# A hybrid attention layer on eight cores: first weights loaded in two parts, constants and bias rows earlier, query copies ahead of a value split

### What does this kernel compute?

```python
SEQ, D_MODEL, HEAD_DIM, H_A, H_B, G_B = 512, 1024, 64, 8, 8, 2
...
def hybrid_layer(x, c, w_in, w_out, cmp_pe, cmp_w1, cmp_w2, w_ada, b_ada, ln_g, ln_b, rel_bias):
    B, S, _ = x.shape
    shift, scl, gate = jnp.split(c @ w_ada + b_ada, 3, axis=-1)
    h = x * (1 + scl[:, None]) + shift[:, None]
    qa, ka, va, za, qb, kvb, gb, zb = jnp.split(h @ w_in, IN_OFFSETS, axis=-1)
    heads = lambda t, n: t.reshape(B, S, n, HEAD_DIM).transpose(0, 2, 1, 3)
    qscale = HEAD_DIM ** -0.5
    o_a = dilated_attention(heads(qa, H_A) * qscale, heads(ka, H_A), heads(va, H_A), rel_bias[:, :H_A].T)
    o_a = o_a.transpose(0, 2, 1, 3).reshape(B, S, D_A)
    q_b = (heads(qb, H_B) * qscale).reshape(B, G_B, R_B, S, HEAD_DIM)
    k_c, v_c, k_s, v_s, k_w, v_w = [heads(t, G_B) for t in jnp.split(kvb, 6, axis=-1)]
    kc = compress(k_c, cmp_pe[0], cmp_w1[0], cmp_w2[0])
    vc = compress(v_c, cmp_pe[1], cmp_w1[1], cmp_w2[1])
    tbl_b = rel_bias[:, H_A:].T.reshape(G_B, R_B, N_BUCKETS)
    o_b = nsa_attention(q_b, kc, vc, k_s, v_s, k_w, v_w, jax.nn.sigmoid(gb), tbl_b)
    o_b = o_b.reshape(B, H_B, S, HEAD_DIM).transpose(0, 2, 1, 3).reshape(B, S, D_B)
    y = jnp.concatenate([o_a * jax.nn.silu(za), o_b * jax.nn.silu(zb)], axis=-1) @ w_out
    return layer_norm(ALPHA * x + (1 + gate[:, None]) * y, ln_g, ln_b)

def setup_inputs(seed: int = 0) -> dict:
    key = jax.random.key(seed)
    ks = jax.random.split(key, 12)
    f32 = jnp.float32
    col_scale = jnp.concatenate([
        jnp.ones(2 * D_A, f32), jnp.full((D_A,), BETA, f32), jnp.ones(D_A + D_B, f32),
        jnp.tile(jnp.repeat(jnp.array([1.0, BETA], f32), D_KV_B), 3),
        jnp.ones(3 * H_B + D_B, f32)])
    return {
        'x': jax.random.normal(ks[0], (BATCH, SEQ, D_MODEL), f32),
        'c': jax.random.normal(ks[1], (BATCH, D_MODEL), f32),
        'w_in': jax.random.normal(ks[2], (DEPTH, D_MODEL, D_IN), f32) * D_MODEL ** -0.5 * col_scale,
        'w_out': jax.random.normal(ks[3], (DEPTH, D_MIX, D_MODEL), f32) * D_MIX ** -0.5 * BETA,
        'cmp_pe': 0.02 * jax.random.normal(ks[4], (DEPTH, 2, CMP_LEN, HEAD_DIM), f32),
        'cmp_w1': jax.random.normal(ks[5], (DEPTH, 2, CMP_LEN * HEAD_DIM, CMP_HIDDEN), f32) * (CMP_LEN * HEAD_DIM) ** -0.5,
        'cmp_w2': jax.random.normal(ks[6], (DEPTH, 2, CMP_HIDDEN, HEAD_DIM), f32) * CMP_HIDDEN ** -0.5,
        'w_ada': jax.random.normal(ks[7], (DEPTH, D_MODEL, 3 * D_MODEL), f32) * 0.1 * D_MODEL ** -0.5,
        'b_ada': 0.01 * jax.random.normal(ks[8], (DEPTH, 3 * D_MODEL), f32),
        'ln_g': 1.0 + 0.01 * jax.random.normal(ks[9], (DEPTH, D_MODEL), f32),
        'ln_b': 0.01 * jax.random.normal(ks[10], (DEPTH, D_MODEL), f32),
        'rel_bias': 0.1 * jax.random.normal(ks[11], (N_BUCKETS, H_TOT), f32),
    }
```

### What does the change do?

- ScalarE issues the load of the bias constants ahead of that of the columns.
- Piece f 0 is loaded in two parts, columns 256 to 768 (values) and then 0 to 256 (keys), and `split_hi` of it becomes two activations, each behind its part. TensorE does the four value products of hi x hi behind the first, the two key products behind the second.
- TensorE makes the bias rows ahead of 9 warm-up products (13 before); then it waits for `ada(0, 1)` and does 5 more. VectorE copies the bias rows between `ada(0, 0)` and `ada(0, 1)`, not behind both.
- On ScalarE `split_hi(VA[1])` moves behind the copies of the queries, on VectorE `split_lo(VA[1])` behind the low part of the queries and `keys_whole(1)`.
- `bias_copy(1)` on ScalarE moves from unit 6 to unit 5.

```diff
--- before.py
+++ after.py
@@ -58,7 +58,7 @@
 IN_KT = 5
 NHI = 5
 PAIRS = 8
-WARM = 3, 13, 0
+WARM = 3, 9, 5
 
 SIDES = (0, 320), (320, 512)
 
@@ -223,6 +223,7 @@
             return ps[:, 512 * b + a:512 * b + a + n]
 
         T_BANK, OB_BANK, S_BANK = 0, 1, 2
+        F_KEYS, F_VALUES = (0, 256), (256, 768)
         F_KA, F_VA, F_BANKS = (1, 0), (4, 5, 2, 3), (4, 5, 2, 3, 1, 0)
         QT_BANK, Q_BANK, VA_BANK = 0, 7, (4, 6, 7, 5)
         HID_BANK, HT_BANK, C2_BANK = 1, 6, 5
@@ -244,7 +245,7 @@
         hi_set, lo_dve, lo_pool, w_used, plain_used = (sem(n) for n in ("hi_set", "lo_dve", "lo_pool", "w_used", "plain_used"))
         p1_done, ka_done, ka_set, v_ev, k_hi, k_lo = (
             sem(n) for n in ("p1_done", "ka_done", "ka_set", "v_ev", "k_hi", "k_lo"))
-        f_done, f_act, f_dve = sem("f_done"), sem("f_act"), sem("f_dve")
+        f_in, f_hi, f_done, f_act, f_dve = (sem(n) for n in ("f_in", "f_hi", "f_done", "f_act", "f_dve"))
         bt_set, w1_used = sem("bt_set"), sem("w1_used")
         q_done, yq_set, qt_done, qd_his, qd_los = (sem(n) for n in ("q_done", "yq_set", "qt_done", "qd_his", "qd_los"))
         gb_done, gb_exp, g_set = (sem(n) for n in ("gb_done", "gb_exp", "g_set"))
@@ -396,6 +397,12 @@
             def load(n):
                 if n >= EARLY + NRAW:
                     raw_free(sp, n - NRAW)
+                if STREAM[n] == ("f", 0):
+                    a, b = F_VALUES
+                    sp.dma_start(slot(n)[:, a:b], stream[n][:, a:b]).then_inc(f_in, 16)
+                    a, b = F_KEYS
+                    sp.dma_start(slot(n)[:, a:b], stream[n][:, a:b]).then_inc(landing(n), 16)
+                    return
                 cols_of = slice(0, widths.get(STREAM[n][0], 4 * P if STREAM[n] == ("va", 0) else PC))
                 sp.dma_start(slot(n)[:, cols_of], stream[n][:, cols_of]).then_inc(landing(n), 16)
 
@@ -480,8 +487,8 @@
 
         @block.scalar
         def _(act):
+            act.dma_start(pt[0:N_B + 2, 0:TROW + 16], consts).then_inc(consts_in, 16)
             act.dma_start(cols[:, :], cols_in).then_inc(small_in, 16)
-            act.dma_start(pt[0:N_B + 2, 0:TROW + 16], consts).then_inc(consts_in, 16)
 
             def split_hi(n):
                 src = landed(act, SPLIT[n])
@@ -560,7 +567,13 @@
                 scaled(h_full[:, SEQ * (k % 2):SEQ * (k % 2) + SEQ], src, k).then_inc(hf_set, 1)
 
             h_rounded(0)
-            split_hi(F[0])
+            at = PLACE["f", 0]
+            w = slice(*F_VALUES)
+            act.wait_ge(f_in, 16)
+            nc.scalar.activation(part(0, F[0])[:, w], slot(at)[:, w], ACT.Copy).then_inc(f_hi, 1)
+            w = slice(*F_KEYS)
+            act.wait_ge(landing(at), 16)
+            nc.scalar.activation(part(0, F[0])[:, w], slot(at)[:, w], ACT.Copy).then_inc(hi_set, 1)
             h_whole(0)
             split_hi(P1[0])
             for nth in range(0, 6, 2):
@@ -580,10 +593,10 @@
             split_hi(KA[1])
             bias_rows(act, 0)
             split_hi(VA[0])
-            split_hi(VA[1])
             queries_y()
             queries_hi(0)
             queries_hi(1)
+            split_hi(VA[1])
             act.wait_ge(gb_done, 1)
             nc.scalar.activation(eg, bank(OB_BANK, 0, 24), ACT.Exp, scale=-1.0).then_inc(gb_exp, 1)
             bias_copy(0)
@@ -607,7 +620,7 @@
                     split_hi(n)
                 if i == 1:
                     bias_rows(act, 1)
-                if i == 6:
+                if i == 5:
                     bias_copy(1)
 
             act.wait_ge(z_done, 1)
@@ -666,9 +679,9 @@
                                         hhv[:, k, :].bitcast(F32), ALU.subtract).then_inc(hl_set, 1)
 
             ada(0, 0)
-            ada(0, 1)
             dve.wait_ge(row_mm, 1)
             nc.vector.tensor_copy(trow, ps[0:16, 0:TROW]).then_inc(row_set, 1)
+            ada(0, 1)
             split_lo(F[0])
             h_rest(0)
             split_lo(P1[0])
@@ -719,12 +732,11 @@
             blocks_of(1)
             keys_whole(0)
             split_lo(VA[0])
-            split_lo(VA[1])
-
             dve.wait_ge(qd_his, 2)
             low(q_lo[:, :].rearrange("p (r t) -> p r t", r=4), half_pairs(bank(QT_BANK), 0),
                 q_hi[:, :].rearrange("p (r t) -> p r t", r=4), -HD ** -0.5).then_inc(qd_los, 1)
             keys_whole(1)
+            split_lo(VA[1])
 
             dve.wait_ge(gb_exp, 1)
             link(nc.vector.tensor_scalar(eg, eg, 1.0, None, ALU.add))
@@ -908,11 +920,11 @@
             for half in range(2):
                 mm(bank(C_BANK + half), ones[0:1, :], c_row[:, 512 * half:512 * half + 512], start=True, stop=True)\
                     .then_inc(c_mm, 1)
-            warm_up(WARM[1])
-
             pe.wait_ge(consts_in, 16)
             mm(ps[0:16, 0:512], rel, onehot[:, 0:512], start=True, stop=True)
             mm(ps[0:16, 512:TROW], rel, onehot[:, 512:TROW], start=True, stop=True).then_inc(row_mm, 1)
+            warm_up(WARM[1])
+            pe.wait_ge(ada_set, 2)
             warm_up(WARM[2])
 
             def key_value_products(b, n, k, which_w, which_h, start, stop):
@@ -947,15 +959,20 @@
                         pe.wait_ge(hl_set, k + 1)
                     yield which_w, which_h
 
-            for which_w, which_h in step(F[0], 0):
-                for b in F_BANKS:
-                    first = not which_w and not which_h
-                    if first and b == 1:
-
-                        pe.wait_ge(row_set, 1)
-                    ins = first_products(b, which_w, which_h, first)
-                    if which_h:
-                        ins.then_inc(f_done, 1)
+            pe.wait_ge(hh_set, 1)
+            pe.wait_ge(f_hi, 1)
+            for b in F_VA:
+                first_products(b, 0, 0, True)
+            pe.wait_ge(hi_set, F[0] + 1)
+            pe.wait_ge(row_set, 1)
+            for b in F_BANKS[NT:]:
+                first_products(b, 0, 0, True)
+            lo_wait(pe, F[0])
+            for b in F_BANKS:
+                first_products(b, 1, 0, False)
+            pe.wait_ge(hl_set, 1)
+            for b in F_BANKS:
+                first_products(b, 0, 1, False).then_inc(f_done, 1)
             for k in range(KT - 1):
                 for which_w, which_h in step(P1[k], k):
                     for b in (6, 7, *F_BANKS) if k == 0 else P1_BANKS:
```

### Where does the old version spend its time?

One profiled execution on the slowest core, in us unless ns is written; L12 is line 12 of the kernel. 1 busy time (PEld: TensorE's weight loads), 2 busy tenths in 40 slices (PEclk: granted clock), 3 DMA queues, 4 the chain that ended last, 5 costly groups with the idle time before them and its releaser, 6 DMA issues.

```text
span 155.8 us, 2355 instructions; the slowest of 8 cores (152.5 to 155.8 us)
## 1 busy us (share of the span) xinstructions
PE 146.6 (94%) x892; PEld 104.9 (67%) x892; DVE 95.4 (61%) x172; ACT 57.0 (37%) x91; POOL 12.8 (8%) x22
## 2 busy tenths in 40 slices
PE   6996999999999999999999999999998999999940
PEld 4494787888888888885367776868754554475730
DVE  0055498888868667497162424639969857462364
ACT  3306365346435435900150552503249342244000
POOL 6100000000000000000210150191000000000000
PEclk9999699999999999999999999999999999999995
DMA  5799999999999999999963999999999999950001
GB/s 46 229 235 341 323 349 340 252 345 368 288 287 317 328 352 340 352 276 290 337 237 56 332 283 289 276 306 345 351 313 369 334 320 386 349 108 4 0 0 67
DMA packets 13363, 41.76 MB, mean 268 GB/s; under 512 B 1652, under 2 KB 2164, under 8 KB 13352
## 3 DMA queue, kind: packets, MB, share of 16 engines
q1 hardware_dynamic: 12596, 40.39, 81.4%
q10 hardware_dynamic: 756, 1.22, 3.3%
HBM read 41.31 MB, written 0.30 MB: 267 GB/s over the span
## 4 chain that ended last, share of the span: by engine, by line
PE 84%; DMA 7%; ACT 3%; DVE 2%; SPq 1%; issue 1%; DVEq 0%
PE ps L928 21%; PE ps L998 9%; PE ps L924 7%; DMA before_kt<-in_stream 7%; PE ps L890 7%; PE ps L892 6%; PE ps L891 6%; PE ps L1254 4%; PE ps L1142 4%; PE ps L1089 3%; PE ps L935 3%; PE ps L1106 2%; PE ps L1067 2%; PE ps L1118 1%; ACT tb L495 1%; PE ps L937 1%
## 5 line engine op out<-in xcount | busy, mean ns | idle before, releaser
L490 ACT ACTIVATE w_hi<-raw 128x1024 fp32r<-128x1024 f32 (+2 forms) x11 | 11.1, 1011 | 13.5 <-DMA raw<-in_stream 13.5
L642 DVE TENSOR_TENSOR raw_lo<-raw,w_hi 128x1024 fp32r<-128x1024 f32 (+2 forms) x9 | 11.6, 1292 | 7.2 <-ACT w_hi L490 7.1
L757 DVE CUSTOM_DVE_ANT_0 lg<-ps,tb 128x512 f32<-128x512 f32 x12 | 8.2, 689 | 10.9 <-PE ps L1067 7.0
L998 PE MATMUL ps<-raw,ho 128*64 128x512 f32 x64 | 14.8, 599 | 0.0
L504 ACT ACTIVATE lg<-lg,small 128x512 f32<-128x512 f32 x12 | 8.7, 724 | 16.6 <-DVE small L757 16.6
L928 PE MATMUL ps<-h_lo,w_hi 128*128 128x512 f32 x48 | 13.4, 393 | 0.0
L928 PE MATMUL ps<-h_hi,w_hi 128*128 128x512 f32 x48 | 12.6, 393 | 0.0
L890 PE MATMUL ps<-w_hi,h_hi 128*128 128x512 f32 x28 | 11.4, 409 | 0.0
L892 PE MATMUL ps<-w_hi,h_lo 128*128 128x512 f32 x28 | 11.0, 391 | 0.0
L891 PE MATMUL ps<-raw_lo,h_hi 128*128 128x512 f32 x28 | 10.9, 390 | 0.0
L546 ACT ACTIVATE h_hi<-raw,small 128x512 fp32r<-128x512 f32 x6 | 4.9, 819 | 15.8 <-DVE small L653 13.1
(11 more groups left out here) (190 smaller groups left out, 269.3 us busy)
## 6 DMA issues: line engine op xcount, KB each, us to landing
raw<-in_stream SPq DMA_DIRECT2D x61, 512.0 KB, 13.3
raw<-in_stream SPq DMA_DIRECT2D x7, 256.0 KB, 16.8
before_kt<-in_stream SPq DMA_DIRECT2D x3, 512.0 KB, 9.2
tb<-in_stream SPq DMA_DIRECT2D x3, 512.0 KB, 13.5
tb<-bias_rows ACTq DMA_DIRECT2D x4, 272.0 KB, 10.5
raw<-in_stream SPq DMA_DIRECT2D x2, 448.0 KB, 10.6
before_kt<-in_stream SPq DMA_DIRECT2D x1, 384.0 KB, 11.0
before_kt<-in_stream SPq DMA_DIRECT2D x1, 256.0 KB, 9.7
```

What stands on the lines that cost most here:

```text
L490: nc.scalar.activation(part(0, n)[:, w], src[:, w], ACT.Copy).then_inc(hi_set, 1)
L642: nc.vector.tensor_tensor(part(1, n)[:, w], src[:, w], part(0, n)[:, w].bitcast(F32), ALU.subtract)\
L998: ins = mm(bank(b)[OWN * half:OWN * half + OWN, :], HO[:, k, :], piece[:, 512 * half:512 * half + 512], start=k == 0, stop=k == KT - 1)
```

### How fast was the old version?

| what | value |
|---|---|
| times of two runs | 175.27 and 157.78 us, median 166.53 us |
| the profiled execution: its own time | 157.59 us |
| its span on the slowest core (core 1) | 155.8 us |
| spans of the 8 cores | 152.5 to 155.8 us |
| PE busy | 146.6 us, 94% of the span |
| DVE, ACT, POOL busy | 61%, 37%, 8% |
| granted TensorE clock, mean by core | 0.976 (core 1), 0.991 to 0.995 (the others) |
| warm-up products, L902 | 13 of them from 6.70 us to 12.03 us |
| share of the chain that ended last | PE 84%, DMA 7% (`before_kt`), ACT 3%, DVE 2% |

### What happened to the run time?

The edit saved 1.1% of the run time.

The changed kernel takes 155.88 us (median of 18 runs, lowest 155.26) against 157.96 us for the kernel before (17 runs). Executions in which a die ran at a lower clock (about 175 us), or that took over 1.5% longer than the fastest of the same kernel, are in these medians but not in the ratio of the two, which is 0.9891 with a 95% interval of 0.9859 to 0.9924. The change makes the kernel about 1.1% or 1.7 us faster. The profiled executions have spans of 155.8 us before and 153.7 us after on their slowest cores.

A forecast was written before the change was run, and what follows sets the result against it. The prediction took TensorE as the bound, started by a load and ScalarE's split. Start 0.3 plus clock 1.7 made 2.0 us, of which 1.0 stays; with 0.5 late, 1.5 us off 157.7 gives 156.2 us, range 154.9 to 157.6.

The forecast's parts named there:

- The start held by the warm-ups: Before TensorE's first products: five new warm-ups wait for the second modulation product, end near 14.2 us; start gains about 0.3 us.
- The clock kept by filling TensorE's idle time: Ahead of the first products: warm-ups fill 1.21 us of idle time, the clock holds, 1.7 us gained in the first piece.
- The gain given back from 2.0 to 1.0 us at the second block: Second block waits for h_hi, estimated near 24.8 us (25.94 before), so about 1.0 of 2.0 us stays.
- The late bias copy: Late in the kernel: the 1.9 us copy fits ScalarE's idle time, TensorE's 0.53 us wait for hidden rows goes; 0.5 us.
- The queries' reordering: At the queries' copies: gives nothing, as TensorE doesn't wait there.
- The two-part load of the first weights: At the start: with the values' 512 columns loaded and split first, that split ends near 13.7 us instead of 14.36 us.
- The way to a slower kernel: Smaller loads and later value split hold TensorE up; 6 us more at half speed costs 3 us: 161 us; chance 0.04.

### Why was the prediction right, and which of its steps missed?

The forecast was 156.2 us, 1.5 us less than 157.7 us, and within 2%; measured were 155.88 us and a ratio of 0.9891 [0.9859, 0.9924], 1.7 us. The size came out, but only part of the reasoning did, and the largest part of the gain has a cause that the forecast didn't have.

The main cause of the gain is the exchange of ScalarE's two small loads at the very start, constants ahead of columns. Done alone on the kernel before, it gave 0.9922 [0.9883, 0.9961]; all changes at the start together gave 0.9935 [0.9896, 0.9974]; the changed kernel with only this exchange undone was back at 0.9984 [0.995, 1.0017], which is no clean measure, as TensorE there also waited 0.6 to 3.5 us for the constants. With the columns first, a core moved 79 to 203 GB/s from 3 to 5 us in five profiles, with the constants first 249 to 352 GB/s in five. That isn't idle time of the DMA engines: the profile's busy share there is 0.86 or more with the columns first, on all but three of 40 cores (0.52 to 0.63), and 0.77 or more with the constants first.

With the constants first the second modulation product, which waits for the second of the large pieces (asc 0), began at 8.86 to 9.36 us in the kernel before with the exchange alone, against 8.75 to 11.26 us without it, and the first weights' split at 12.51 us at the latest instead of 13.52 us (up to 14.65 us in other profiles of kernels with the old order and the old place of the bias rows). The forecast didn't name this exchange at all. Why a core moves more with this order was not shown. The Trainium skill (DMA: Bandwidth & Descriptors, "Issuing engines are not separate DMA queues") says that transfers of all issuing engines run on the same 16 DMA engines and interleave there. The trace agrees that the small loads share with the stream: whichever of the two came second landed late, the constants, 79 KB issued near 1.2 us, only at 7.4 to 10.3 us in the changed kernel with the columns first.

The time counts the slowest of eight cores, and the forecast was read from one core, the slowest of the profile, as if all were like it. That core's start was no usual one: the first weights' split began between 10.87 and 13.52 us on the eight cores, and only this core lost its clock. The median core span went from 154.0 to 153.5 us, the slowest from 155.8 to 153.7 us, in one execution of each. Over many executions the changed kernel with the first weights loaded in one part, which is as fast as the whole change, shows the same: on its chip the median core went from 153.8 to 153.2 us, the slowest from 155.4 to 153.7 us. That the late cores gain most isn't so on every chip, though. The exchange of the loads alone was measured on one where the kernel before had more cores with a fallen clock (21 of 120, not 7 of 136), and there the median core gained 1.1 us and the slowest 1.3 us.

- The start held by the warm-ups: the forecast had first products near 14.2 us, since five warm-ups stand ahead of them. Right: 14.29 us on the slowest core, 14.22 us in the median, though the weights were split by 12.5 to 13.1 us. Its reason, a wait for the second modulation product near 12.1 us, was off: on the slowest core that product was over at 10.8 us, and the 14 warm-ups from 8.7 to 14.5 us ran without a gap. The median core before had begun at 13.54 us, so the usual core starts 0.7 us later than before.
- The clock kept by filling TensorE's idle time, worth 1.7 us: right for the core that it was read from, where the 18 products of the first piece took 5.8 us before and 4.2 us after, but missed as the main cause. In 24 cores of three profiles with the old start 6 fell to 0.50 (1.2 GHz) behind a wait of 1.2 to 2.4 us for the weights. None fell in the profile with five warm-ups added to the kernel before, nor in that with the exchange of the loads alone, where no warm-up was added. Over all executions the warm-ups do hold the clock: with five added to the kernel before, none of 96 cores had a mean clock below 0.985, the mark of such a fall, against 7 of 136 without them, and with the exchange alone 4 of 88 still had, against 21 of 120. But filling alone gave 0.9977 [0.9947, 1.0006], which isn't told from no change, since on the late core the weights stay late (first products at up to 15.64 us) and the median core's first products come 0.6 us later. A clock that doesn't fall brings little while the first loads land late. The Trainium skill (TensorE: Matmul & The Clock Gate, "HAM oscillation — how this bites in real kernels") says that a wait for DMA can put the engine back to the low clock. The traces agree, in that a fall to 0.50 followed a wait for loaded weights here.
- The gain given back from 2.0 to 1.0 us at the second block: missed. `h_hi` of that block was estimated at 24.8 us and came at 24.14 us, and the block began at 24.19 us instead of 25.99 us, 1.80 us earlier; at the query projection it was still 1.79 us (72.02 to 70.23). VectorE's two modulation products for that block began at 19.60 and 21.94 us, each 1.80 us earlier than before (21.40 and 23.74 us), and neither waited for a load, as the estimate had assumed. On the median core, which had lost no clock before, the second block began 0.2 us later than before (24.10 for 23.87 us).
- The late bias copy, 0.5 us: right. Moved alone, it gave 0.9965 [0.9931, 0.9999], and TensorE's wait of 0.52 us for the hidden rows was gone on all 8 cores; over the runs both the median and the slowest core gained 0.6 us.
- The queries' reordering, worth nothing: missed. Alone it gave 0.9969 [0.994, 0.9998], just told from no change. TensorE doesn't wait there on the core that the forecast read, but on another it waited 0.65 us, and on one core of another profile 2.0 us, with the clock at 0.50 behind it. ScalarE stood waiting for a load that the queries' copies didn't need.
- The two-part load of the first weights: the forecast took it to save 0.7 us that the warm-ups then hide. Right in that it brings nothing: with one part the kernel was at 0.9901 [0.9871, 0.9931], as fast as the whole change.
- The way to a slower kernel, a longer time at half clock, didn't come about: no core of the changed kernel was below 1.00 between 12 and 24 us.

The parts add up, as far as intervals of 0.3% to 0.4% on each can tell: 0.65% for the start, 0.35% for the late copy and 0.31% for the queries make 1.3%, against the 1.1% measured for the whole. The exchange of the loads alone has 0.78%, so nothing that could be measured is left to the warm-ups, the earlier bias rows and the load in two parts together. That the forecast's sum was near the time is partly luck: it was too high in what the warm-ups bring and in what is given back, and left out the loads' order and the queries.

Open is why the order of the two small loads matters, and what decides whether the clock falls. Waits of 1.72 us (the kernel before with five more warm-ups) and of 2.4 us (one core with only the queries moved) were followed by the full clock, a wait of 1.21 us in the kernel before by half of it.

### What carries over to other kernels?

Read the first loads on every core, not only on the slowest, when the time is that of the slowest: a stage whose start varies by 2.7 us from core to core (10.87 to 13.52 us here) costs its worst case. Compare the cores over many executions, too: one profile had 1 late core of 8, the next 3. Try the order of small loads at the start of a kernel that streams at full rate, as they can decide when the first large pieces land, and put no engine that has finished work to hand on behind a wait for a load that this work doesn't need. Warm-up products that fill a wait also delay the start where there is no wait.

### What did the runs show of the hardware?

- Two loads of 79 KB (34 rows) and 28.5 KB (128 rows) are issued within 0.6 us of each other by ScalarE while SyncE streams pieces of 512 KB. The rate from 3 to 5 us goes by their order: 79 to 203 GB/s with the small rows first (40 cores), 249 to 352 GB/s with the large rows first (40 cores), with the DMA engines busy on nearly all cores in both. The order brings bytes earlier, and not more of them: by the rates from 1 us on, two neighbouring cores together had moved 0.79 to 1.06 MB by 5 us with the small rows first and 1.34 to 1.51 MB with the large rows first, but by 11 us 4.39 to 4.90 MB and 4.48 to 4.90 MB. In the changed kernel the columns, loaded second, landed at 7.1 us (2.4 us from issue to landing in the kernel before, 5.7 us after).
- The bytes moved at the start differ within pairs of neighbouring cores (0 and 1, 2 and 3, and so on) and hardly between pairs. From 1 to 11 us the sum of a pair lay between 4.39 and 4.90 MB in all 40 pairs of the ten profiles, but one core of each pair was ahead by 0.35 to 1.06 MB. In the kernel before, cores 1, 3 and 6 were behind their neighbours 0, 2 and 7 and began the first weights' split at 13.52, 13.38 and 13.09 us, the neighbours at 10.94, 10.87 and 10.95 us. Cores 0 and 1:

```profile
9.00:11.00 2.00, 2.00 (x16) 2.00 (x15) 1.12 (x2) 0.78 (x2) 0.00 (x0) 1.00 1.02 415
...
9.00:11.00 2.00, 2.00 (x11) 2.00 (x11) 0.71 (x3) 0.00 (x0) 0.00 (x0) 1.00 0.93 253
```

  Which core of a pair is behind changes from profile to profile; what decides it was not shown.
- The clock column is no full account of TensorE's rate at the start. Core 4 of the changed kernel did 12 records of warm-up products in 2 us and then 12 in 1 us, with 1.00 granted in both stretches:

```profile
10.00:12.00 2.00, 2.00 (x12) 2.00 (x12) 0.79 (x2) 0.81 (x1) 0.00 (x0) 1.00 1.01 320
12.00:13.00 1.00, 1.00 (x12) 1.00 (x11) 0.00 (x0) 0.86 (x3) 0.00 (x0) 1.00 0.90 302
```
